# Token tiles loaded ahead of the modulation tiles, and the second in-projection tile lagging the first

## The chip, the cores and the metric

The kernel is one program on one NeuronCore of a Trainium2 chip. The metric is device time in microseconds (us) of one execution; what counts is the median of several executions. TensorE (PE) multiplies matrices, VectorE (DVE), ScalarE (ACT) and GpSimd (POOL) do the elementwise work, and SyncE (SP) issues nearly all DMA transfers. Each engine runs its own instructions in program order and waits on semaphores for the others.

## The reference, cut to what matters

One layer of a diffusion backbone: token mixing (latent attention beside a bidirectional state-space scan) and a feed-forward part, for 1024 latent and 256 prompt tokens of width 1024. The part touched here is the front of the layer:

```python
m = silu(cond) @ w_mod + b_mod                      # adaLN: 6 vectors of 1024, for latent and for prompt tokens
sh1, sc1, gt1, sh2, sc2, gt2 = split(m, 6)
h = rms_norm(x, g_pre_mix) * (1 + sc1) + sh1        # x is (1280, 1024)
proj = h @ w_in                                     # in-projection, cut into q, kv, k_rope, z, xbc, dt
```

Everything is float32; the large products are made of three passes (hi*hi, hi*lo, lo*hi) of rounded parts.

## The kernel before

The 1280 tokens are ten tiles of 128 (x0 to x9; x0 to x7 latent, x8 and x9 prompt). Transposed, h stands as 8 blocks k of 128 features by 1280 tokens, and the tokens are taken in three column blocks of 512, 512 and 256. Step n of 24 is one feature block of one column block: n = 0 to 7 for the first 512 tokens, 8 to 15 for the second, 16 to 23 for the prompt tokens.

`phase_front` runs these kinds of work through one hand-written order for each engine:

- **Modulation blocks** (`FirstMod`, k = 0 to 7): TensorE multiplies the conditioning with 1 MB of w_mod (`pe_product`, L252, 16 rows of the trace a block), ScalarE copies the row (`act_row`, L261), TensorE turns it to a column (`pe_turn`, L268), VectorE adds bias and gain (`dve_col`, L276 and L279). Only then are shift and scale of feature block k known. w_mod comes in halves of 512 KB (L243).
- **Norm of a token tile** (`NormStage`): ScalarE squares and sums (L211), VectorE takes the mean (L220), GpSimd raises it to -1/2 (L215), VectorE scales the tile (L225). The token tiles are 512 KB each (L205).
- **Step n** (`Turn`): TensorE transposes four (or two) token tiles (L164), ScalarE modulates (L175), VectorE makes the hi part (L182) and the lo part (L184). The last signals `h_ready`.
- **In-projection runs**: for step n each output tile m of w_in takes three matmuls (`split3`, L373 to L375) of 512 (or 256) columns. A "run" below is these three for one step and one output tile. Tile 0 holds the rotary key columns and dt ("rope"), tile 1 the first kv columns. The two tiles of w_in that come first are accumulated while h is still being made; all later tiles follow when h is complete.

In TensorE's order a modulation block k >= 2 is: product k, transposes of step k, the runs of step k-2 for tile 0 and for tile 1, turn of block k. From step 8 on it is transposes of step n and then both runs of step n-2. The first transposes of the second column block (n = 8) wait for x4 to x7 to be scaled; these four norms are spread over the modulation blocks 4 to 7 (`X_IN`), one each, in ScalarE's and VectorE's orders.

After step 23 comes `rope`: ScalarE copies halves of tile 0 (L757, L758), VectorE multiplies with the table (L1018 to L1020), and TensorE then does ten small transposes of dt (L1224) and the product `fold` (L1228), and goes on with the third tile of w_in. Tile t uses PSUM banks `bank(t)`; `used` counts finished tiles.

SyncE issues all loads from one queue in this order: cond, w_mod block 0, cols, const, x0 to x3, w_mod block 1, two tiles of w_in, blocks 2 to 4, then x4, block 5, x5, block 6, x6, block 7, x7, x8, x9, the rotary table, and what comes later.

## Time and profile before

| | |
|---|---|
| Median of 3 runs | 1706.19 us (1704.79 to 1706.74) |
| Profiled execution, its own time | 1708.22 us |
| Span of the profiled execution | 1706.4 us, mean granted clock 0.992 |
| TensorE busy | 1643.4 us (96% of the span) |
| TensorE idle before x0 to x3 are scaled | 7.18 us, until 16.82 |
| TensorE idle before x4 to x7 are scaled | 3.12 us, until 51.92 |
| TensorE idle before dt transposes and fold | 4.79 us, until 84.63 |
| Third in-projection tile begins | 89.86 us |

TensorE is busy nearly all the time, so a time is read at TensorE: what it waits for, and how fast it goes. A timeline row gives start, duration, engine, line, operation, output and inputs, and in brackets the idle time before it and what ended it.
### The profile page before, as it was taken

The numbers are of one execution on the slowest core, as the hardware profiler recorded it, in microseconds if no ns is written. First come the engines' busy times: TensorE is split into PE (matmuls) and PEld (weight loads), VectorE is DVE, ScalarE is ACT, GpSimd is POOL, SyncE is SP. The second block draws the span as 40 slices with busy tenths as digits, with TensorE's granted clock in tenths as the row PEclk, the third lists the DMA queues.
The fourth block names the chain that finished last, engine by engine and source line by source line (L and its number), as shares of the span: only waits on it lengthen the run. The fifth ranks groups of instructions, "written<-read, shape, count | busy, mean of one in ns | idle before, by whom it ended". The sixth has DMA issues, their size and how long they took to land. (4 is left out here: it accounts for less than half of the span.)

```text
span 1706.4 us, 24870 instructions
## 1 busy us (share of the span) xinstructions
PE 1643.4 (96%) x9786; PEld 1455.8 (85%) x9795; DVE 988.4 (58%) x1562; ACT 681.7 (40%) x1188; POOL 77.6 (5%) x116
## 2 busy tenths in 40 slices
PE   6899999999899999989999999999999999999997
PEld 4678778878788888878888999999999999888886
DVE  3634735258755646564588555455555555467788
ACT  3541112335544535453665333333333333434453
POOL 1011000024100000000010000000000000000011
PEclk9999999999999999999999999999999999999999
DMA  9233442013300000204321222222212215673355
GB/s 374 81 136 117 157 147 90 2 35 86 106 1 19 13 1 1 93 25 173 124 80 62 80 104 100 76 88 89 100 70 102 104 72 192 227 234 96 123 167 187
DMA packets 76292, 176.35 MB, mean 103 GB/s; under 512 B 10353, under 2 KB 26945, under 8 KB 74129
## 3 DMA queue, kind: packets, MB, share of 16 engines
q1 hardware_dynamic: 72080, 169.75, 28.4%
q0 software_dynamic: 4096, 5.01, 0.9%
q8 instruction: 79, 1.29, 0.3%
q14 instruction: 37, 0.30, 0.1%
HBM read 131.02 MB, written 43.70 MB: 102 GB/s over the span
## 5 line engine op out<-in xcount | busy, mean ns | idle before, releaser
L373 PE MATMUL psF<-gv,gu_ring 128*128 128x320 f32 x1224 | 379.3, 310 | 3.8 <-DVE gv L2645 3.1
L375 PE MATMUL psF<-gv,gu_ring 128*128 128x320 f32 x1224 | 378.9, 310 | 0.0
L374 PE MATMUL psF<-gv,gu_ring 128*128 128x320 f32 x1224 | 378.8, 310 | 0.0
L373 PEld LDWEIGHTS psF<-gv,gu_ring 128*128 128x128 f32 x1224 | 230.5, 188 | 4.7 <-issue 3.5
L374 PEld LDWEIGHTS psF<-gv,gu_ring 128*128 128x128 f32 x1224 | 230.4, 188 | 0.0
L375 PEld LDWEIGHTS psF<-gv,gu_ring 128*128 128x128 f32 x1224 | 230.4, 188 | 0.0
L373 PE MATMUL psF<-d_w_ring,d_hid_ring 128*128 128x512 f32 x360 | 140.2, 389 | 0.0
L374 PE MATMUL psF<-d_w_ring,d_hid_ring 128*128 128x512 f32 x360 | 140.1, 389 | 0.0
L375 PE MATMUL psF<-d_w_ring,d_hid_ring 128*128 128x512 f32 x360 | 140.1, 389 | 0.0
L373 PE MATMUL psP<-hT_hi,win_hi 128*128 128x512 f32 (+1 forms) x336 | 125.0, 372 | 3.1 <-DVE win_lo L907 1.6
L375 PE MATMUL psP<-hT_hi,win_lo 128*128 128x512 f32 (+1 forms) x336 | 120.6, 359 | 0.0
L374 PE MATMUL psP<-hT_lo,win_hi 128*128 128x512 f32 (+1 forms) x336 | 120.5, 359 | 0.0
L2445 ACT ACTIVATE hraw<-psF 128x320 f32<-128x320 f32 x130 | 56.7, 438 | 149.8 <-PE psF L375 148.5
L2695 DVE TENSOR_TENSOR hraw<-hraw,psF 128x320 f32<-128x320 f32 x132 | 63.3, 484 | 41.2 <-ACT hraw L2445 35.2
L1774 DVE TENSOR_TENSOR pt_lo<-psPT,pt_hi 128x512 fp32r<-128x512 f32 (+1 forms) x104 | 58.3, 581 | 40.7 <-ACT pt_hi L1650 40.7
L373 PEld LDWEIGHTS psF<-d_w_ring,d_hid_ring 128*128 128x128 f32 x360 | 67.6, 188 | 14.5 <-DVE hraw L2884 0.5
L374 PEld LDWEIGHTS psF<-d_w_ring,d_hid_ring 128*128 128x128 f32 x360 | 67.6, 188 | 14.1
L375 PEld LDWEIGHTS psF<-d_w_ring,d_hid_ring 128*128 128x128 f32 x360 | 67.6, 188 | 13.9
L2487 ACT ACTIVATE d_hid_ring<-d_hid 128x640 fp32r<-128x640 f32 x54 | 40.0, 741 | 98.2 <-PE psF L375 98.2
L2441 ACT ACTIVATE gu_ring<-raw_gu 128x512 fp32r<-128x512 f32 x65 | 40.9, 629 | 95.7 <-PE psF L375 95.7
L373 PEld LDWEIGHTS psP<-hT_hi,win_hi 128*128 128x128 f32 x336 | 64.3, 191 | 17.3 <-issue 6.5
L2752 DVE TENSOR_TENSOR d_hid_ring<-d_hid,d_hid_ring 128x640 fp32r<-128x640 f32 x54 | 44.4, 823 | 53.8 <-ACT d_hid_ring L2487 53.6
(434 smaller groups left out, 3391.1 us busy)
## 6 DMA issues: line engine op xcount, KB each, us to landing
hid_variants<-hraw SPq DMA_DIRECT2D x77, 320.0 KB, 2.2
d_hid<-hid_variants SPq DMA_DIRECT2D x58, 320.0 KB, 3.0
m_wring<-in_w_mod SPq DMA_DIRECT2D x16, 1024.0 KB, 4.9
d_b<-in_w_down SPq DMA_DIRECT2D x44, 256.0 KB, 4.4
win_raw<-in_w_in SPq DMA_DIRECT2D x18, 512.0 KB, 5.8
w_mod_staged<-in_w_mod SPq DMA_DIRECT2D x16, 512.0 KB, 14.7
d_hid_more<-hid_variants SPq DMA_DIRECT2D x19, 320.0 KB, 3.3
raw_gu<-in_w_gate SPq DMA_DIRECT2D x11, 512.0 KB, 3.7
```

The costliest lines, as they stand in the source:

```text
L373: pe.matmul(out, w_hi, x_hi, start=first, stop=False, skip_group_check=onto)
L374: pe.matmul(out, w_hi, x_lo, start=False, stop=False, skip_group_check=onto)
L375: return pe.matmul(out, w_lo, x_hi, start=False, stop=last, skip_group_check=onto)
L1774: dve.tensor_tensor(pt_lo[:, g[0]:g[-1] + 1, r:r + P], psPT[:, (g0 + i) % 2, 0:len(g), :], pt_hi[:, g[0]:g[-1] + 1, r:r + P].bitcast(F32), ...
L2441: act.activation(w_slot(q)[:, 0, :], block_of(r, n), ACT.Copy).then_inc(wv_hi, 1)
L2445: act.activation(dst[:, chunk(c)], psA(n, c), ACT.Copy).then_inc(copied, 1)
L2487: act.activation(ring_h(e, 0), hr[e % HR], ACT.Copy).then_inc(h_hi, 1)
L2695: dve.tensor_tensor(dst[:, chunk(c)], src[:, chunk(c)], bank(c), ALU.add).then_inc(added, 1)
L2752: dve.tensor_tensor(ring_h(e, 1), hr[e % HR], ring_h(e, 0).bitcast(F32), ALU.subtract).then_inc(h_lo, 1)
```

## The change

1. Loads (SyncE): cols, const and x0 to x3 go ahead of w_mod block 0; w_in's first tile follows block 0, its second follows block 2; x4 to x7 follow block 7. Nothing is added or taken out.
2. ScalarE and VectorE: the squares and scalings of x0 to x3 stand ahead of the first modulation block; the norm of x4 begins in block 7, those of x5 to x7 stand behind the modulation of step 7. x8 and x9 are one step later each (`X_LATER`).
3. TensorE: in the modulation blocks 2 to 7 tile 0 runs as before, one step each, and tile 1 starts at block 5 with step 0 (`LAG = 5`): blocks 2 to 4 hold one run instead of two. Behind block 7 stand five runs, then the transposes of step 8. From step 10 on each step has tile 0's run alone, but for four steps that also take one of tile 1 (`BESIDE`); tile 1's steps 12 to 23 stand at the end, behind tile 0's last run. No instruction stands in TensorE's first idle time.
4. Rope (VectorE): the two multiplications come first and the copy of the prompt's rotary columns last; the wait for ScalarE's second copy moves with it.

```diff
@@ -460,8 +460,9 @@
 
         turn = Turn(L, L.xn, turn_bank, conv[:, 0:1024].rearrange("p (a n) -> p a n", a=2), L.hT_hi, L.hT_lo, L.scale1,
                     L.mod[:, 0:KD, :])
-        X_IN = {4: 4, 5: 5, 6: 6, 7: 7}
-        X_LATER = {8: 8, 9: 9}
+        X_LATER = {9: 8, 10: 9}
+        LAG = 5
+        BESIDE = {13: (8,), 14: (9,), 15: (10,), 18: (11,)}
         cond_loaded, const_loaded, cond_ready = (L.sem(n) for n in ("cond_loaded", "const_loaded", "cond_ready"))
         loaded = [L.sem(f"win_loaded{i}") for i in range(2)]
         (hi_ready, lo_ready, used, act_read, dve_read, conv_ready, conv_read, dch, ach, mod_done, c_loaded, t_loaded,
@@ -563,19 +564,17 @@
                           L.dram["x_prompt"][(t - NT_LAT) * P:(t - NT_LAT + 1) * P, :], t)
 
             sp.dma_start(cond[:], L.dram["cond"]).then_inc(cond_loaded, 16)
-            first.load(sp, 0)
             sp.dma_start(L.cols[:], L.dram["cols"]).then_inc(const_loaded, 16)
             sp.dma_start(L.const[:], L.dram["const"]).then_inc(const_loaded, 16)
             for t in range(4):
                 x_load(t)
-            for k in range(1, KD):
+            for k in range(KD):
                 first.load(sp, k)
-                if k == 1:
+                if k == 0:
                     load(0)
+                elif k == 2:
                     load(1)
-                if k in X_IN:
-                    x_load(X_IN[k])
-            for t in range(8, NT):
+            for t in range(4, NT):
                 x_load(t)
             sp.dma_start(table[:], L.dram["rope_table_in"]).then_inc(t_loaded, 16)
             sp.dma_start(fold_in[:], L.dram["fold_in"]).then_inc(t_loaded, 16)
@@ -728,20 +727,19 @@
 
             act.wait_ge(cond_loaded, 16)
             act.activation(scond[:], cond[:], ACT.Silu).then_inc(cond_ready, 1)
-            first.act_row(act, 0)
             for t in range(4):
                 norm.act_square(act, t)
-            turn.act(act, 0, first.scaled)
-            first.act_row(act, 1)
-            split(0)
-            for k in range(2, KD + 1):
-                turn.act(act, k - 1, first.scaled)
+            for k in range(KD):
+                first.act_row(act, k)
+                if k == 0:
+                    split(0)
+                elif k == KD - 1:
+                    norm.act_square(act, 4)
+                turn.act(act, k, first.scaled)
                 if k == 2:
                     split(1)
-                if k < KD:
-                    first.act_row(act, k)
-                if k in X_IN:
-                    norm.act_square(act, X_IN[k])
+            for t in range(5, 8):
+                norm.act_square(act, t)
             for n in range(KD, 3 * KD):
                 if n in X_LATER:
                     norm.act_square(act, X_LATER[n])
@@ -977,23 +975,24 @@
             dve.tensor_copy(L.cond_q[:].rearrange("p k (g r) -> p (k g) r", g=2), across(scond[:], P // 8)
                             ).then_inc(cond_ready, 1)
             norm.dve_mean(dve, 0)
-            dve.wait_ge(const_loaded, 32)
-            first.dve_col(dve, 0)
             for t in range(1, 4):
                 norm.dve_mean(dve, t)
                 norm.dve_scale(dve, t - 1)
             norm.dve_scale(dve, 3)
-            turn.dve(dve, 0)
-            split(0)
-            for k in range(2, KD + 1):
-                first.dve_col(dve, k - 1)
-                turn.dve(dve, k - 1)
+            dve.wait_ge(const_loaded, 32)
+            for k in range(KD):
+                first.dve_col(dve, k)
+                if k == 0:
+                    split(0)
+                elif k == KD - 1:
+                    norm.dve_mean(dve, 4)
+                turn.dve(dve, k)
                 if k == 2:
                     split(1)
-                if k - 1 in X_IN:
-                    norm.dve_scale(dve, X_IN[k - 1])
-                if k in X_IN:
-                    norm.dve_mean(dve, X_IN[k])
+            for t in range(5, 8):
+                norm.dve_scale(dve, t - 1)
+                norm.dve_mean(dve, t)
+            norm.dve_scale(dve, 7)
             for n in range(KD, 3 * KD):
                 if n in X_LATER:
                     norm.dve_mean(dve, X_LATER[n])
@@ -1014,10 +1013,10 @@
                     dve.wait_ge(t_loaded, 32)
                     until(dve, m)
                     dve.wait_ge(swapped, 1)
+                    chain.mark(dve.tensor_tensor(conv[0:64, :], src[0:64, 0:T], table[0:64, :], ALU.mult))
+                    chain.mark(dve.tensor_tensor(conv[64:128, :], conv[64:128, :], table[64:128, :], ALU.mult))
                     dve.wait_ge(dt_copied, 1)
-                    chain.mark(dve.tensor_copy(rope_p[:], src[:, N_LAT:T]))
-                    chain.mark(dve.tensor_tensor(conv[0:64, :], src[0:64, 0:T], table[0:64, :], ALU.mult))
-                    chain.link(dve.tensor_tensor(conv[64:128, :], conv[64:128, :], table[64:128, :], ALU.mult))
+                    chain.link(dve.tensor_copy(rope_p[:], src[:, N_LAT:T]))
                     dve.sem_inc(dve_read, 1)
                 elif kind == "fold":
                     decays()
@@ -1174,40 +1173,55 @@
                     mod.pe_turn(pe, MOD_EARLY + n - 1)
                 mod.pe_product(pe, MOD_EARLY + n)
 
-            def first_tiles(n, which):
+            def first_tile(m, n):
 
                 b, k = turn.steps[n]
                 c0, w = BLOCKS[b]
                 pe.wait_ge(turn.h_ready, n + 1)
                 if n == 0:
-                    pe.wait_ge(lo_ready, which[-1] + 1)
+                    pe.wait_ge(lo_ready, m + 1)
                 if n == KD:
                     pe.wait_ge(first.row_ready, KD)
                 if n == 2 * KD:
                     pe.wait_ge(turn.modulated, 2 * KD)
-                for m in which:
-                    mm = split3(pe, bank(m)[:, b, :w], w_hi[:, m, k, :], w_lo[:, m, k, :], L.hT_hi[:, k, c0:c0 + w],
-                                L.hT_lo[:, k, c0:c0 + w], k == 0, k == KD - 1)
-                    if n == 3 * KD - 1:
-                        mm.then_inc(used, 1)
+                mm = split3(pe, bank(m)[:, b, :w], w_hi[:, m, k, :], w_lo[:, m, k, :], L.hT_hi[:, k, c0:c0 + w],
+                            L.hT_lo[:, k, c0:c0 + w], k == 0, k == KD - 1)
+                if n == 3 * KD - 1:
+                    mm.then_inc(used, 1)
 
             pe.wait_ge(cond_ready, 2)
             first.pe_product(pe, 0)
             pe.wait_ge(const_loaded, 32)
+            turn.pe(pe, 0, norm.xn_ready)
             first.pe_turn(pe, 0)
-            turn.pe(pe, 0, norm.xn_ready)
+            turn.pe(pe, 1, norm.xn_ready)
             for k in range(1, KD):
                 first.pe_product(pe, k)
-                turn.pe(pe, k, norm.xn_ready)
                 if k >= 2:
-                    first_tiles(k - 2, (0, 1))
+                    turn.pe(pe, k, norm.xn_ready)
+                    first_tile(0, k - 2)
+                if k >= LAG:
+                    first_tile(1, k - LAG)
                 first.pe_turn(pe, k)
-            for n in range(KD, 3 * KD + 2):
+            first_tile(0, KD - 2)
+            first_tile(1, KD - LAG)
+            first_tile(1, KD - LAG + 1)
+            first_tile(0, KD - 1)
+            first_tile(1, KD - LAG + 2)
+            turn.pe(pe, KD, norm.xn_ready)
+            first_tile(1, KD - LAG + 3)
+            turn.pe(pe, KD + 1, norm.xn_ready)
+            first_tile(1, KD - LAG + 4)
+            for n in range(KD + 2, 3 * KD + 2):
                 if n == 2 * KD:
                     pe.wait_ge(first.col_ready, KD)
                 if n < 3 * KD:
                     turn.pe(pe, n, norm.xn_ready)
-                first_tiles(n - 2, (0, 1))
+                first_tile(0, n - 2)
+                for late in BESIDE.get(n, ()):
+                    first_tile(1, late)
+            for n in range(KD + 4, 3 * KD):
+                first_tile(1, n)
             pe.wait_ge(turn.modulated, 3 * KD)
             mod_step(0)
             for m, (kind, i) in enumerate(SEQUENCE):
```

On ScalarE the four norms of x4 to x7 move; these are the rows from modulation block 5 to step 8 (L211 is a square, L261 a row copy, L175 a modulation). Before:

```order
17 L261 ACTIVATE m1_rows_80<-psP 128x256
18 L211 ACTIVATE n1_junk_81,n1_small<-xbcT 128x1024
19 L175 ACTIVATE conv_acc<-psP,mod,scale1 128x512
20 L261 ACTIVATE m1_rows_80<-m2_psM 128x256
21 L211 ACTIVATE n1_junk_81,n1_small<-xbcT 128x1024
22 L175 ACTIVATE conv_acc<-psP,mod,scale1 128x512
23 L261 ACTIVATE m1_rows_80<-psP 128x256
24 L211 ACTIVATE n1_junk_81,n1_small<-xbcT 128x1024
25 L175 ACTIVATE conv_acc<-psP,mod,scale1 128x512
```

The changed kernel has on ScalarE, from the same modulation block to the same step:

```order
16 L261 ACTIVATE m1_rows_80<-psP 128x256
17 L175 ACTIVATE conv_acc<-psP,mod,scale1 128x512
18 L261 ACTIVATE m1_rows_80<-m2_psM 128x256
19 L175 ACTIVATE conv_acc<-psP,mod,scale1 128x512
20 L261 ACTIVATE m1_rows_80<-psP 128x256
21 L211 ACTIVATE n1_junk_81,n1_small<-xbcT 128x1024
22 L175 ACTIVATE conv_acc<-psP,mod,scale1 128x512
23 L211 ACTIVATE n1_junk_81,n1_small<-xbcT 128x1024 x3
24 L175 ACTIVATE conv_acc<-psP,mod,scale1 128x512
```

The squares of x4, x5 and x6 have left the modulation blocks; three squares now stand together between the modulation of step 7 and that of step 8.

On TensorE modulation block 2 loses its second run (L252 is the product, L164 transposes, L373 to L375 a run, L268 the turn); these rows go from the end of that block's first run to block 3's product, and blocks 3 and 4 lose theirs alike:

```order
 L374 MATMUL psP<-hT_lo,win_hi 128x512
 L375 MATMUL psP<-hT_hi,win_lo 128x512
-L373 MATMUL psP<-hT_hi,win_hi 128x512
-L374 MATMUL psP<-hT_lo,win_hi 128x512
-L375 MATMUL psP<-hT_hi,win_lo 128x512
 L268 MATMUL m_psC<-const,m_rows 128x2 x2
 L252 MATMUL psP<-w_mod_staged,cond_q 32x256 x8
```

The three rows with a minus are tile 1's run of step 0, which now stands in block 5.

At TensorE's end of the front the changed kernel has, behind tile 0's last run (rows 146 to 148), tile 1's runs of steps 12 to 23, of which the first and the last are shown, and then the first modulation step of the next phase (L325), dt's transposes and fold:

```order
148 L375 MATMUL psP<-hT_hi,win_lo 128x256
149 L373 MATMUL psP<-hT_hi,win_hi 128x512
150 L374 MATMUL psP<-hT_lo,win_hi 128x512
151 L375 MATMUL psP<-hT_hi,win_lo 128x512
...
182 L373 MATMUL psP<-hT_hi,win_hi 128x256
183 L374 MATMUL psP<-hT_lo,win_hi 128x256
184 L375 MATMUL psP<-hT_hi,win_lo 128x256
185 L325 MATMUL m2_psM<-m2_wring,cond_q_79 32x256 x8
186 L1238 MATMUL m2_psC<-const,xbcT 128x16 x10
187 L1242 MATMUL psP<-conv_acc,fold_in 128x512 x2
```

Before, tile 0's last run stood one run ahead of L325; now twelve runs stand between them.

## Rows read from the trace of the kernel before

**Rows 1.** Stretches: length, busy us (count) by engine, PEclk, DMA share, GB/s.

```profile
30.00:35.00 5.00, 5.00 (x28) 3.38 (x20) 1.12 (x2) 1.15 (x2) 0.00 (x0) 1.00 1.00 400
50.00:55.00 5.00, 3.08 (x10) 2.47 (x11) 3.25 (x7) 2.86 (x6) 0.55 (x1) 0.73 0.26 106
85.00:90.00 5.00, 5.00 (x16) 2.81 (x15) 1.78 (x4) 0.00 (x0) 0.00 (x0) 0.52 0.65 229
```

**Rows 2.** Timeline of TensorE, first 36 us: start, us, instruction [idle before].

```profile
17.87 1.94 PE L252 MATMUL psP<-w_mod_staged,cond_q 128*32 128x256 f32 x16
...
26.01 0.76 PE L373 MATMUL psP<-hT_hi,win_hi 128*128 128x512 f32 x1 [1.60 <-DVE win_lo L907]
...
28.71 0.85 PE L268 MATMUL m_psC<-const,m_rows 128*128 128x2 f32 x4
29.48 1.93 PE L252 MATMUL psP<-w_mod_staged,cond_q 128*32 128x256 f32 x16
31.35 1.11 PE L164 MATMUL psP<-const,xbcT 128*128 128x128 f32 x4
32.11 0.78 PE L373 MATMUL psP<-hT_hi,win_hi 128*128 128x512 f32 x1
...
35.45 1.07 PE L252 MATMUL m_psM<-w_mod_staged,cond_q 128*32 128x256 f32 x16
```

**Rows 3.** Timeline of TensorE, end of modulation blocks 5 to 7, step 8.

```profile
41.66 0.50 PE L268 MATMUL m_psC<-const,m_rows 128*128 128x2 f32 x4
42.09 1.07 PE L252 MATMUL m_psM<-w_mod_staged,cond_q 128*32 128x256 f32 x16
43.09 0.66 PE L164 MATMUL psP<-const,xbcT 128*128 128x128 f32 x4
43.50 0.48 PE L373 MATMUL psP<-hT_hi,win_hi 128*128 128x512 f32 x1
...
44.98 0.50 PE L268 MATMUL m_psC<-const,m_rows 128*128 128x2 f32 x4
...
48.30 0.50 PE L268 MATMUL m_psC<-const,m_rows 128*128 128x2 f32 x4
51.92 0.80 PE L164 MATMUL psP<-const,xbcT 128*128 128x128 f32 x4 [3.12 <-DVE xbcT L225]
```

**Rows 4.** Timeline of VectorE and GpSimd, norm of x7 and step 7.

```profile
48.45 0.14 DVE L220 TENSOR_SCALAR n_small<-n_small 128x1 f32<-128x1 f32 x1
48.68 0.55 POOL L215 TENSOR_TENSOR n_small<-n_small 128x1 f32<-128x1 f32 x1 [2.77 <-DVE n_small L220]
...
50.04 0.43 DVE L182 CAST hT_hi<-conv_acc 128x512 fp32r<-128x512 f32 x1 [0.85 <-ACT conv_acc L175]
50.50 0.69 DVE L184 TENSOR_TENSOR hT_lo<-conv_acc,hT_hi 128x512 fp32r<-128x512 f32 x1
51.11 0.75 DVE L225 TENSOR_SCALAR xbcT<-xbcT,n_small 128x1024 f32<-128x1024 f32 x1
```

**Rows 5.** Timeline of ScalarE and TensorE, rope and fold.

```profile
78.57 1.23 ACT L757 ACTIVATE conv_acc<-psP 64x1280 f32<-64x1280 f32 x1 [1.55 <-PE psP L375]
...
84.63 1.25 PE L1224 MATMUL m_psC<-const,xbcT 16*128 16x16 f32 x10 [4.79 <-DVEq L1021]
85.81 4.40 PE L1228 MATMUL psP<-conv_acc,fold_in 128*128 128x512 f32 x6
89.86 0.58 PE L373 MATMUL psP<-hT_hi,win_hi 128*128 128x512 f32 x1
```

**Rows 6.** One tile's DMA issues in a window: duration ns, start; time to landing.

```profile
L205 SPq DMA_DIRECT2D xbcT<-in_x_sample x1: 495/495/495, 4.5 to 4.5; - x1
...
DMA to landing us min/median/max: 9.0/9.0/9.0
...
L243 SPq DMA_DIRECT2D w_mod_staged<-in_w_mod x2: 648/793/938, 5.1 to 6.1; - x2
...
DMA to landing us min/median/max: 9.8/9.9/10.1
```

## Prediction, made before the changed kernel ran

> **What bounds the kernel now.** I read the page first: TensorE is busy nearly all of the span, so time is lost or won only where TensorE stands still or runs slowly. Then the table of stretches over the front of the layer, which the change touches, then TensorE's timeline there, and last the other engines' timelines where TensorE's rows name them.
>
> The stretches show two things. The granted clock is given as 0.73 at 50 to 55 us and 0.52 at 85 to 90 us: the engine falls to its lower level of 1.2 GHz behind an idle time [rows 1]. And 30 to 35 us is given as 1.00, which the timeline contradicts: two runs (six matmuls) take 28.71 - 26.01 = 2.70 us there [rows 2] against 44.98 - 43.50 = 1.48 us later [rows 3]. So TensorE starts low and reaches 2.4 GHz shortly before 35.45, where a product takes 1.07 us instead of 1.93 [rows 2]. The prices of a modulation block's parts, from start to start:
>
> - low: product 31.35 - 29.48 = 1.87, transposes 32.11 - 31.35 = 0.76, two runs 2.70, turn 29.48 - 28.71 = 0.77 [rows 2]; one run alone half of 2.70 and 0.05 for its slower first matmul, 1.40 (an estimate);
> - full: turn 42.09 - 41.66 = 0.43, product 43.09 - 42.09 = 1.00, transposes 0.41, two runs 1.48 [rows 3]; one run 0.78 (an estimate made alike). A block is 44.98 - 41.66 = 3.32.
>
> After block 7 (48.30 + 0.43 = 48.73) TensorE waits 3.12 us until x4 to x7 are scaled, and starts step 8 at 51.92 [rows 3]; VectorE had to do step 7 before it could scale x7, at 51.11 [rows 4]. At the end it waits 4.79 us for rope and does the dt transposes and fold at the low level; the third tile begins at 89.86 [rows 5]. From there on nothing in the program's order changes, so I take the start of the third tile as the change's whole effect.
>
> On the clock a rule of the Trainium skill helps to choose between column and row: "TensorE: Matmul & The Clock Gate", Part 1, "What's actually happening", says that the throttled state is the default and that activity lifts it. By the column TensorE would run at full clock from the start, its long early rows would be inherent and no order could shorten them: the sum below would come to the late case, 1712.6 us. By the rule it is 1701.6. The rows side with the rule.
>
> **The change, step by step.**
>
> *Start.* Product 0 now waits for cond, cols, const, x0 to x3 and w_mod block 0, the very bytes that were in front of x3's end before. That landed at 4.54 + 9.0 = 13.6 us [rows 6], so product 0 starts at 13.6. Block 1 landed in halves 1.3 us apart (5.1 + 9.8 and 6.1 + 10.1) [rows 6]; with w_in's first tile between, it lands at 13.6 + 3 x 1.3 = 17.5, just in time. x0 to x3 land 1 MB earlier than before and are scaled by then, so TensorE's old wait for them goes; the wait for block 0 stands in its place.
>
> *Blocks 0 to 7 at the low level.* 13.6 + product 1.87 + transposes 0.76 + turn 0.77 + transposes 0.76 + product 1.87 = 19.6. Now nothing stands between product 1 and its turn, so TensorE waits for ScalarE's copy of the row. No row here prices that; L182's 0.43 for twice the columns [rows 4] and the product's tail of 0.07 bound it by 0 and 0.8; I take 0.6. Turn: 21.0. Blocks 2 to 4 hold one run, 1.87 + 0.76 + 1.40 + 0.77 = 4.80 each: 25.8, 30.6, 35.4. Blocks 5 to 7 hold two, 6.10 each: 41.5, 47.6, 53.7. Before, the same point was 48.73, with three runs more done. So all hangs on when the clock rises.
>
> *The rise.* Before, TensorE's last idle time ended at 26.01 and the level was full by 35.45, 9.4 us later [rows 2]. The third rise: 0.52 over 85 to 90 us means 4.8 us of low level, so it came at 89.8, 5.2 us after work resumed at 84.63 [rows 1, 5]. In the new order the last idle ends at 20.2, which puts the rise between 25.4 and 29.6. I take 29.6, the row with the same kind of work. Block 3 began at 25.8, so 0.23 of its run and its turn are left: 0.55 at full clock, 30.15. Block 4: 1.00 + 0.41 + 0.78 + 0.43 = 2.62, 32.8. Blocks 5 to 7: 3 x 3.32, 42.7. With the rise at 25.4 it is 40.8.
>
> *The wait for x4 to x7.* It doesn't go, it grows. Before, VectorE scaled the last of the four 51.11 - 48.73 = 2.38 us after block 7 [rows 3, 4]. Now it scales the first of them then, and three follow, each a mean, GpSimd's power and a scaling that wait for one another: 0.23 + 0.55 + 0.75 = 1.53 [rows 4]. 2.38 + 3 x 1.53 + 0.75 + 0.1 = 7.8 from block 7 to step 8, against 51.92 - 48.73 = 3.19: step 8 at 50.5. The five runs put there cover 3.5 us of it; about 4 us of idle time stay, and the clock falls again, as it did behind 3.12 us. Bounds of this term: 7.0, if ScalarE's squares run well ahead, and 8.5.
>
> *From step 8 to the third tile.* Before: 89.86 - 51.92 = 37.94 [rows 3, 5]. Two runs of step 6 and 7 are already done: - 1.48. Rope: ScalarE's and VectorE's chain takes 84.63 - 78.57 = 6.1 us [rows 5], less 1.2 since the second copy no longer stands ahead of the multiplications; behind tile 0's last run stand twelve runs of tile 1, 4 x 0.74 + 8 x 0.36 = 5.8 (half as many columns in the eight, an estimate), and a modulation step. The 4.79 us of idle time go. If that cover failed by a late step, at most those 4.79 come back. Without the idle time the clock stays up: fold, 89.86 - 85.81 = 4.05 at the low level, halves: - 2.0. Against that, steps with one run leave VectorE no slack: it needs 0.46 + 0.69 = 1.15 a step [rows 4], TensorE 0.41 + 0.78 = 1.19. The norms of x8 and x9 now push in, 2 x (0.14 + 0.75) = 1.8, and the shorter prompt steps lose some 0.1 each over eight steps: + 2.6, bounds 0 (the runs put beside steps 13 to 18 catch up all) and 4.8 (none). The lower level behind the longer idle time holds over one-run steps: + 0.5, bounds 0 and 3. Together 37.94 - 1.48 - 4.79 - 2.0 + 2.6 + 0.5 = 32.8; third tile at 50.5 + 32.8 = 83.3.
>
> SyncE's moved loads cost nothing further: x7 has the same bytes in front of it as before, and all tiles of x are there before their squares come up.
>
> **The sum.** 89.86 - 83.3 = 6.6 us earlier. The profiled execution's own time is 1708.22, so 1701.6 us. That is 2.03 above the median of the runs shown. If the whole of that is profiling, the median would be 1699.6; if it is how late the clock rose in this one execution, 1701.6 stands. I keep 1701.6.
>
> **The rivals.**
>
> *The clock rises late, at the place in the program where it did before.* Before, it rose as the second pair of runs ended. The new order's second pair ends in block 6: 41.5 + 2.63 + 2.70 = 46.8. Then block 7 ends at 46.8 + 0.43 + 3.32 = 50.6, 7.9 later than forecast: 1709.5 us, or 1707.5 if the 2.03 come off. For it: from 17.87 on TensorE did products and transposes with little idle time, and was still low at 26.01 [rows 2]. Against it: the third rise came with no such pair.
>
> *The clock doesn't rise in the modulation blocks at all (slower).* Fewer runs in blocks 2 to 4, and a start only at 13.6, leave all eight blocks at the low level: block 7 ends at 53.7, 11.0 later, 1712.6 us (1710.6). It decides if product 7, at 47.6, still takes 1.9 us. For it: at 48.73 before, 13 us had already been run at full clock; against it: that TensorE is gapless from 20.2.
>
> *The gain is lost to VectorE.* If steps 8 to 23 go at VectorE's pace throughout (4.8 instead of 2.6) and the clock stays low for 3 us more there, the third tile comes 4.7 later: 1706.3, no change. For it: 1.15 against 1.19 is no margin. Against it: four steps get a second run.
>
> **How the numbers follow.** Forecast 0.53, late rise 0.22, no rise 0.12, lost to VectorE 0.13. The forecast's own range is 1698.5 (early rise, offset off) to 1704. About 0.2% (3.4 us) is what a measurement of this kernel can tell from no change: faster is below 1702.8, slower above 1709.6. The forecast gives faster 0.43 and same 0.10; the late rise same 0.14 and slower 0.08; no rise slower 0.10, same 0.02; the third rival same 0.12, faster 0.01. Sum: faster 0.44, same 0.38, slower 0.18. The range leaves out the no-rise case and half of the late rise's upper end: 1698.5 to 1709.5.
>
> **What would show it.** Product 0 starts near 13.6 and the transposes of step 0 follow it without idle time. The products' rows turn from 1.9 to 1.07 us: at block 3 or 4 in my forecast, at block 7 in the late case. Block 7's turn ends near 42.7. Before step 8 there is an idle time of about 4 us that ends with VectorE's scaling of x7. No idle time stands before the dt transposes, and fold takes half as long. I am wrong if product 5 is still at the low level, if step 8 waits much less or more than 7.8 us behind block 7, or if TensorE waits more than 4 us in steps 8 to 23 together.

## The result, and the profile after

The changed kernel takes 1696.8 us (median of 4 runs, 1695.9 to 1698.5), the kernel before 1706.5 beside it (4 runs, 1704.8 to 1709.1): a ratio of 0.9943, 95% interval 0.9928 to 0.9959. It is faster, by more than forecast, and the time lies below the range. On two other chips the medians were 1697.5 against 1704.1 (ratio 0.9963, 0.9950 to 0.9977) and 1697.2 against 1704.2 (0.9958, 0.9943 to 0.9972). The profiled execution of the changed kernel took 1697.26 us, its span is 1695.4.

TensorE's timeline of the changed kernel (start, us, instruction, idle time before it and what ended it):

```profile
13.97 1.94 PE L252 MATMUL m_psM<-w_mod_staged,cond_q 128*32 128x256 f32 x16 [13.97 <-DMA w_mod_staged<-in_w_mod]
...
18.00 1.07 PE L252 MATMUL psP<-w_mod_staged,cond_q 128*32 128x256 f32 x16
19.57 0.61 PE L268 MATMUL m_psC<-const,m_rows 128*128 128x2 f32 x4 [0.50 <-ACT m_rows L261]
...
24.13 1.07 PE L252 MATMUL psP<-w_mod_staged,cond_q 128*32 128x256 f32 x16 [1.13 <-DMA w_mod_staged<-in_w_mod]
...
39.46 0.48 PE L373 MATMUL psP<-hT_hi,win_hi 128*128 128x512 f32 x1
...
47.14 0.66 PE L164 MATMUL psP<-const,xbcT 128*128 128x128 f32 x4 [3.42 <-DVE xbcT L225]
...
48.48 1.05 PE L164 MATMUL psP<-const,xbcT 128*128 128x128 f32 x4
...
75.65 0.78 PE L1238 MATMUL m_psC<-const,xbcT 16*128 16x16 f32 x10
76.36 2.42 PE L1242 MATMUL psP<-conv_acc,fold_in 128*128 128x512 f32 x6
78.43 0.58 PE L373 MATMUL psP<-hT_hi,win_hi 128*128 128x512 f32 x1
```

- Product 0 at 13.97 still takes 1.94 us, product 1 at 18.00 takes 1.07: the clock rose in between, 4 us at most after TensorE's first work. Before, product 3 at 29.48 was still low [rows 2]. TensorE then runs ahead of the loads: it waits 1.13 us for w_mod block 3.
- Block 7 ends at 39.46, where the first of the five runs behind it starts (48.73 before, [rows 3]); step 8 follows 7.68 us later, behind 3.42 us of idle time.
- No idle time stands before the dt transposes, fold takes 78.43 - 76.36 = 2.07 us instead of 4.05 [rows 5], and the third tile starts at 78.43 instead of 89.86: 11.4 us earlier, and the own time is 10.96 us shorter.

VectorE's timeline of the changed kernel, the scaling of x7 and rope:

```profile
46.33 0.75 DVE L225 TENSOR_SCALAR xbcT<-xbcT,n_small 128x1024 f32<-128x1024 f32 x1 [0.66 <-POOL n_small L215]
...
72.07 1.49 DVE L1017 TENSOR_TENSOR conv_acc<-conv_acc,dtT 64x1280 f32<-64x1280 f32 x1
73.59 0.42 DVE L1019 COPY rope_prompt<-psP 128x256 f32<-128x256 f32 x1
```

Step 8 waits for the scaling of x7, as before. Rope is done at 74.0, 1.6 us before TensorE comes to the dt transposes.

The stretches of the changed kernel (us, busy us of TensorE and count, granted clock, DMA share, GB/s); [rows 1] has 0.73 at 50 to 55 and 0.52 at 85 to 90:

```profile
20.00:25.00 5.00, 3.75 (x45) 1.00 1.03 411
45.00:50.00 5.00, 2.86 (x13) 0.81 1.02 411
75.00:80.00 5.00, 5.00 (x38) 1.00 0.74 272
```

Of the two low stretches of before, the one behind step 8's wait is still there, earlier; the one in fold is gone.

### The profile page after: what moved, and what is told of

It reads as the page before. It is cut to its first block and busy times, and to the rows that moved or that the text cites. A ratio compares the mean times of both kernels' runs of the same rounds, so it can differ in the third digit from the quotient of the medians.

```text
span 1695.4 us, 24882 instructions
## 1 busy us (share of the span) xinstructions
PE 1635.9 (96%) x9795; PEld 1450.6 (86%) x9795; DVE 988.7 (58%) x1562; ACT 682.1 (40%) x1188; POOL 77.7 (5%) x116
## 5 line engine op out<-in xcount | busy, mean ns | idle before, releaser
L373 PE MATMUL psF<-gv,gu_ring 128*128 128x320 f32 x1224 | 379.3, 310 | 3.8 <-DVE gv L2659 3.1
L375 PE MATMUL psF<-gv,gu_ring 128*128 128x320 f32 x1224 | 378.8, 309 | 0.0
L373 PEld LDWEIGHTS psF<-gv,gu_ring 128*128 128x128 f32 x1224 | 230.5, 188 | 4.7 <-issue 3.6
L375 PEld LDWEIGHTS psF<-gv,gu_ring 128*128 128x128 f32 x1224 | 230.4, 188 | 0.0
L373 PE MATMUL psF<-d_w_ring,d_hid_ring 128*128 128x512 f32 x360 | 140.2, 389 | 0.0
L375 PE MATMUL psF<-d_w_ring,d_hid_ring 128*128 128x512 f32 x360 | 140.0, 389 | 0.0
L373 PE MATMUL psP<-hT_hi,win_hi 128*128 128x512 f32 (+1 forms) x336 | 124.2, 370 | 2.7 <-DVEq L1064 1.5
L375 PE MATMUL psP<-hT_hi,win_lo 128*128 128x512 f32 (+1 forms) x336 | 119.6, 356 | 0.0
L373 PEld LDWEIGHTS psF<-d_w_ring,d_hid_ring 128*128 128x128 f32 x360 | 67.6, 188 | 14.3 <-DVE hraw L2898 0.5
L375 PEld LDWEIGHTS psF<-d_w_ring,d_hid_ring 128*128 128x128 f32 x360 | 67.6, 188 | 14.1
L373 PEld LDWEIGHTS psP<-hT_hi,win_hi 128*128 128x128 f32 x336 | 63.8, 190 | 17.6 <-issue 4.6
```

What stands on the lines that cost most here:

```text
L373: pe.matmul(out, w_hi, x_hi, start=first, stop=False, skip_group_check=onto)
L375: return pe.matmul(out, w_lo, x_hi, start=False, stop=last, skip_group_check=onto)
```

## The experiments

Ratios are to the kernel before, run on the same chip, with 95% intervals. Experiments that were run once, for their trace, stand in the text alone.

| Kernel | median, us | before, us | ratio |
|---|---|---|---|
| lag alone | 1694.0 (5 runs) | 1704.5 (23) | 0.9936 (0.9923 to 0.9950) |
| lag alone, again | 1694.6 (6) | 1704.2 (11) | 0.9942 (0.9929 to 0.9955) |
| changed kernel, again | 1697.5 (5) | 1704.1 (24) | 0.9963 (0.9950 to 0.9977) |
| changed kernel, third time | 1697.2 (6) | 1704.2 (11) | 0.9958 (0.9943 to 0.9972) |
| late runs only from step 8 | 1697.5 (6) | 1704.2 (11) | 0.9962 (0.9948 to 0.9976) |
| lag in the blocks only | 1701.6 (12) | 1704.5 (23) | 0.9984 (0.9974 to 0.9994) |
| loads, lag of 3 in the blocks only | 1704.6 (11) | 1704.5 (23) | 1.0000 (0.9991 to 1.0008) |
| block 0 first | 1697.4 (6) | 1704.5 (23) | 0.9955 (0.9941 to 0.9969) |
| clock raised early, before | 1702.7 (11) | 1704.1 (24) | 0.9992 (0.9983 to 1.0001) |
| matmuls ahead, changed kernel | 1697.2 (10) | 1704.1 (24) | 0.9962 (0.9950 to 0.9975) |
| norm earlier, changed kernel | 1697.1 (9) | 1704.1 (24) | 0.9962 (0.9948 to 0.9975) |
| lag alone, x4 to x7 later | 1694.9 (6) | 1704.2 (11) | 0.9943 (0.9929 to 0.9957) |

### Which part wins: the lag

**The lag alone.** The kernel before with the changed kernel's order of runs; loads, norms and rope as before.

```
-                    first_tiles(k - 2, (0, 1))
+                    first_tile(0, k - 2)
+                if k >= LAG:
+                    first_tile(1, k - LAG)
...
-                first_tiles(n - 2, (0, 1))
+                first_tile(0, n - 2)
+                for late in BESIDE.get(n, ()):
+                    first_tile(1, late)
```

> The kernel before with the second tile's lag alone; loads, norms and rope stay as before. Theory A (the changed kernel wins 4.8 us ahead of step 8 through the moved loads, which let TensorE reach 2.4 GHz at 17.4 us, and 6.6 us behind it through the lag, whose twelve late runs cover rope): products stay at 1.9 us up to about 35 us as before, the wait for x4 to x7 stays near 3 us, the third tile follows step 8 by about 31.3 us instead of 37.94; about 6 us faster than before, 1700 to 1701. Theory B (the order of the runs alone does it, the loads give nothing): within 1 us of the changed kernel, 1696 to 1698, since w_mod's last block lands 38.6 us into the span and what TensorE gains before that is lost again.

Measured 1694.0: better than either theory, and under the changed kernel's medians on other chips. TensorE's timeline:

```profile
42.15 0.50 PE L268 MATMUL m_psC<-const,m_rows 128*128 128x2 f32 x4
...
46.60 0.60 PE L164 MATMUL psP<-const,xbcT 128*128 128x128 f32 x4
...
76.86 0.58 PE L373 MATMUL psP<-hT_hi,win_hi 128*128 128x512 f32 x1
```

The row at 46.60, step 8's transposes, has no bracket: the five runs behind block 7 cover the wait for x4 to x7, because those tiles are normed inside the blocks as before. The third tile follows 30.3 us later (31.3 to 31.8 in the changed kernel, whose clock falls behind its wait). Since the two kernels had been compared across chips, both were run on one:

> The kernel before with the lag alone, once more, beside the changed kernel on the same chip. Theory M (the moved loads cost: they make block 7 end 3.1 us earlier, but x4 to x7 are then scaled only behind it, TensorE waits 3.4 us for them and its clock falls once more): 1.5 to 3 us faster than the changed kernel, its step 8 without idle time. Rival (the two agree and the first comparison was across chips): within 0.8 us.

> The changed kernel a third time, as the partner of the kernel with the lag alone. Step 8 waits 3.4 us, low level for some us behind it, rise between 17 and 25 us: 1696.5 to 1698, ratio to before 0.9950 to 0.9965.

1694.6 (1692.8 to 1695.4) against 1697.2 (1695.2 to 1698.0): theory M holds, the moved loads, with the norms that moved with them, cost 2.6 us on top of the lag. The traces put it into the front: the third tile starts at 76.86 and 76.36 in the two profiled executions of the lag alone, at 78.43, 80.89 and 78.92 in those of the changed kernel.

**The lag in the blocks only.** The changed kernel, both tiles together from step 8 on.

```
-                for late in BESIDE.get(n, ()):
-                    first_tile(1, late)
-            for n in range(KD + 4, 3 * KD):
-                first_tile(1, n)
+                first_tile(1, n - 2)
```

> The changed kernel with its lag in the modulation blocks, but from step 8 on both tiles run together, so no run is kept back for rope. Theory A: TensorE waits for rope again, some 3 to 5 us, its clock falls, fold takes 4 us instead of 2; step 8 stays at 47.1 and the third tile moves from 78.4 to about 84.3: 1702 to 1703. Rival (VectorE holds the one-run steps back, so that what rope's cover wins is paid in the steps): TensorE's small waits in steps 8 to 23 vanish and the steps get shorter by as much; within 2 us of the changed kernel.

TensorE's timeline:

```profile
48.14 1.12 PE L164 MATMUL psP<-const,xbcT 128*128 128x128 f32 x4 [3.43 <-DVE xbcT L225]
...
79.51 1.24 PE L1235 MATMUL m_psC<-const,xbcT 16*128 16x16 f32 x10 [3.66 <-DVEq L1020]
80.68 4.43 PE L1239 MATMUL psP<-conv_acc,fold_in 128*128 128x512 f32 x6
84.75 0.59 PE L373 MATMUL psP<-hT_hi,win_hi 128*128 128x512 f32 x1
```

Rope's wait is back (3.66 us) and fold is low again (84.75 - 80.68 = 4.07 us). The third tile stands at 84.75 where about 84.3 was expected, and the time is 1701.6 where 1702 to 1703 was; the rival falls. The wait is 1.1 us shorter than the 4.79 of before [rows 5]: that much, to judge by these two traces, rope's new order gives where no runs cover it.

**The late runs only.** The kernel with the lag alone, but with both tiles together up to step 7, the late runs from step 8 on.

```
-        LAG = 5
+        LAG = 2
...
-            first_tile(1, KD - LAG + 4)
+            for n in (KD, KD + 1):
+                turn.pe(pe, n, norm.xn_ready)
+                first_tile(0, n - 2)
+                first_tile(1, n - 2)
```

> The kernel before with both tiles together in the modulation blocks and up to step 7, and the second tile's late runs only from step 8 on. Theory: this is the part that covers rope (4.79 us of idle time and fold at the low level, 2.0 us, less some 1.7 us for VectorE in the one-run steps), 5 us faster than before; the 3.1 us wait before step 8 stays, as only the lag in the blocks covers that. Rival (the cover needs the runs kept back in the blocks too): under 3 us.

TensorE's timeline:

```profile
48.05 1.12 PE L164 MATMUL psP<-const,xbcT 128*128 128x128 f32 x4 [3.12 <-DVE xbcT L225]
...
78.49 0.78 PE L1235 MATMUL m_psC<-const,xbcT 16*128 16x16 f32 x10
...
81.27 0.58 PE L373 MATMUL psP<-hT_hi,win_hi 128*128 128x512 f32 x1
```

The 3.12 us before step 8 are kept and rope's wait is gone; the third tile follows step 8 by 33.2 us instead of 37.94 [rows 3, 5]. The median is 6.7 us under before (4.1 to 8.9 by the interval), where 5 was expected: this part alone is not told from the whole change (1697.2).

### What the loads do

**Loads with a lag of 3 in the blocks only.** The kernel with the lag in the blocks only, and:

```
-        LAG = 5
+        LAG = 3
...
-            first_tile(1, KD - LAG)
-            first_tile(1, KD - LAG + 1)
+            first_tile(1, KD - 3)
+            first_tile(1, KD - 2)
```

> The changed kernel's loads and norms, but the second tile only three steps behind the first in the modulation blocks, and both tiles together from step 8 on. Theory A: blocks 3 and 4 hold one run more, which takes TensorE's 1.13 us wait for w_mod block 3 in part; block 7 ends 0.5 to 1.4 us later than 39.46, step 8 follows it by the same 7.7 us, since that is the norms' chain and not TensorE's; the third tile 36 to 37 us after step 8: 1702.5 to 1704.5, so that the loads alone keep 2 to 4 of the 10 us. Rival (the loads alone win nothing, as the wait before step 8 only grows): 1706, as before.

Measured as before, 1.0000 (1704.6 us beside 1704.5; the rival had said 1706): the rival is right. In TensorE's timeline block 7 ends at 43.78, step 8 follows 7.68 us later as in the changed kernel, and rope's wait is kept:

```profile
51.46 2.64 PE L164 MATMUL psP<-const,xbcT 128*128 128x128 f32 x12 [3.44 <-DVE xbcT L225]
...
80.76 1.24 PE L1233 MATMUL m_psC<-const,xbcT 16*128 16x16 f32 x10 [3.67 <-DVEq L1020]
...
86.01 0.71 PE L373 MATMUL psP<-hT_hi,win_hi 128*128 128x512 f32 x1
```

The moved loads were not run without any lag; this kernel is the nearest to it.

**Block 0 first.** The changed kernel, w_mod block 0 again loaded ahead of the constants.

```
             sp.dma_start(cond[:], L.dram["cond"]).then_inc(cond_loaded, 16)
+            first.load(sp, 0)
...
-                first.load(sp, k)
+                if k > 0:
+                    first.load(sp, k)
```

> The changed kernel with w_mod block 0 loaded ahead of the constants and the token tiles again, so product 0 stands alone near 6 us and TensorE waits for x0 to x3 until about 16.8 us, as in the kernel before. Theory A1 (the clock rises some microseconds into the gapless stretch, wherever that begins): products are full from 20 to 24 us, block 7 ends 0 to 1.5 us later, 1697 to 1698.5. Rival A2 (the lone product with an idle time behind it is what kept the level low until 35 us before): products stay at 1.9 us until 30 us or later, block 7 ends 5 us or more later: 1702 or more.

TensorE's timeline: the transposes of step 0 wait for x0 to x3 as before, product 1 is low, product 2 full:

```profile
16.52 1.09 PE L164 MATMUL psP<-const,xbcT 128*128 128x128 f32 x4 [8.38 <-DVE xbcT L225]
...
19.14 1.94 PE L252 MATMUL psP<-w_mod_staged,cond_q 128*32 128x256 f32 x16
...
22.12 1.07 PE L252 MATMUL m_psM<-w_mod_staged,cond_q 128*32 128x256 f32 x16
```

1697.4 us, so A1: in this execution the idle time behind a lone product did not keep the level low, and with product 0 back at its early place the kernel is as fast as the changed one (1696.8 to 1697.5 on other chips). Two of the executions of the kernel before, below, have that idle time too and were full by 21.00 and 21.73.

**The norms earlier.** The changed kernel with the square of x5 ahead of step 7, and each mean ahead of the scaling before it.

```
                     norm.act_square(act, 4)
+                    norm.act_square(act, 5)
...
-            for t in range(5, 8):
+            for t in range(6, 8):
                 norm.act_square(act, t)
...
             for t in range(5, 8):
+                norm.dve_mean(dve, t)
                 norm.dve_scale(dve, t - 1)
-                norm.dve_mean(dve, t)
```

> The changed kernel with the square of x5 ahead of step 7 on ScalarE and each mean of x5 to x7 ahead of the scaling before it on VectorE, so that GpSimd's power runs beside a scaling. Theory: the wait before step 8 (3.42 us) is this chain and nothing else; its pace falls from 1.48 to 1.25 us a tile (the square) and it begins one tile earlier, so x7 is scaled at about 44.7 us instead of 47.0, step 8 starts 2 us earlier, and the clock may stay up behind it: 2 to 3 us faster than the changed kernel. Rival (another wait takes its place, step 7 on ScalarE comes late behind the square of x5): under 0.7 us faster.

TensorE's timeline:

```profile
39.29 0.50 PE L268 MATMUL m_psC<-const,m_rows 128*128 128x2 f32 x4
...
46.17 0.66 PE L164 MATMUL psP<-const,xbcT 128*128 128x128 f32 x4 [2.28 <-DVE xbcT L225]
...
47.41 1.05 PE L164 MATMUL psP<-const,xbcT 128*128 128x128 f32 x4
```

The wait shrinks by 1.1 us (2.28 for 3.42), half of what was expected, the clock falls all the same, and the time (1697.1, runs from 1693.4 to 1701.2) is not told from the changed kernel's: the rival's forecast, and too wide a spread to settle a gain of 1 us.

**The lag alone, x4 to x7 one block later.** Against the kernel with the lag alone:

```
-        X_IN = {4: 4, 5: 5, 6: 6, 7: 7}
+        X_IN = {5: 4, 6: 5, 7: 6, 8: 7}
...
-            for t in range(8, NT):
+            for t in range(7, NT):
...
+            norm.dve_scale(dve, 7)
```

> The lag alone, with x4 to x7 each loaded and scaled one modulation block later, so w_mod blocks 5 to 7 come 1.3 us earlier, between the loads of before and those of the changed kernel. Theory M: block 7 ends about 1.2 us earlier than with the lag alone, x7 is scaled 44.5 to 45.5 us into the span, which the five runs still cover but for 0.5 us: 0.5 to 1.2 us faster than the lag alone. Rival (any later scaling shows as idle time before step 8 at once): as fast or up to 1.5 us slower.

TensorE's timeline:

```profile
40.46 0.50 PE L268 MATMUL m_psC<-const,m_rows 128*128 128x2 f32 x4
...
45.55 0.66 PE L164 MATMUL psP<-const,xbcT 128*128 128x128 f32 x4 [0.48 <-DVE xbcT L225]
```

The trace does what theory M says (block 7's turn stands at 40.46, with the lag alone at 42.15 and 41.62; 0.48 us of idle time appear), but the median, 1694.9, is as with the lag alone. So the rival's price (as fast) is what was measured; a gain of 1 us is not to be had from it, or not to be seen.

**Rope's old order** in the changed kernel, the copy of the prompt columns first again (run once):

```
+                    dve.wait_ge(dt_copied, 1)
+                    chain.mark(dve.tensor_copy(rope_p[:], src[:, N_LAT:T]))
                     chain.mark(dve.tensor_tensor(conv[0:64, :], src[0:64, 0:T], table[0:64, :], ALU.mult))
-                    chain.mark(dve.tensor_tensor(conv[64:128, :], conv[64:128, :], table[64:128, :], ALU.mult))
-                    dve.wait_ge(dt_copied, 1)
-                    chain.link(dve.tensor_copy(rope_p[:], src[:, N_LAT:T]))
+                    chain.link(dve.tensor_tensor(conv[64:128, :], conv[64:128, :], table[64:128, :], ALU.mult))
```

> The changed kernel with VectorE's old order in rope, the copy of the prompt columns (0.42 us) ahead of the two multiplications, which then wait for ScalarE's second copy (1.23 us). Theory: nothing, since rope's multiplications ended 1.6 us before TensorE came to the dt transposes; they now end 1.1 us later, at about 75.1 for 75.65, and no idle time stands before the dt transposes. Rival (rope's order is what ended the wait): 0.5 to 1.2 us of idle time there, and the clock low in fold.

VectorE's timeline has the last multiplication at 74.23 for 1.49 us, so it ends at 75.7:

```profile
72.38 0.42 DVE L1017 COPY rope_prompt<-psP 128x256 f32<-128x256 f32 x1 [3.38 <-ACT xbcT L756]
...
74.23 1.49 DVE L1019 TENSOR_TENSOR conv_acc<-conv_acc,dtT 64x1280 f32<-64x1280 f32 x1
```

TensorE comes to the dt transposes at 76.21, without idle time. Its time was 1696.1 us. The change in rope is worth nothing that this trace shows in this kernel; the late runs are the cover.

### What the rise of the clock is worth

**Three more executions of the kernel before**, and more of the changed kernel.

> The kernel before again, unchanged, for its trace. Its 47 runs beside the experiments lay between 1700.9 and 1708.2 us with a median near 1704.3, and the execution that the prediction was read from took 1708.22. Theory L (where the clock rises in the blocks differs from execution to execution, and 35.2 us was a late one): the rise comes somewhere between 17 and 35 us, block 7 ends between 43 and 49 us with it, and the own time goes along, 1701 to 1708. Rival (the rise belongs to this order of the program): 35 us again, within 1 us, and the spread comes from later stretches.

> The kernel before once more. Theory L: another place of the rise than in the last look; the end of block 7 moves with it by up to 0.4 us for each us of the rise. Rival: 35 us.

> The kernel before a third time. Theory L and the rival as for the first look. Of the late stretches: the sum from the third tile to the end differs by up to 3 us between executions, as it did from 1615.0 to 1618.4 us over the kernels so far, by low levels of the clock behind idle times that all have.

> The changed kernel once more, unchanged, beside a run of the kernel before on the same chip. The kernels so far reached the full clock at 16.5 to 24.8 us. Theory A (the rise at 17.4 us was what the gain over the forecast came from, and it is this order's): 17 to 18 us again, ratio to before 0.994. Rival (where the rise comes differs from execution to execution, and costs little as the blocks then wait for w_mod): another place of the rise, up to 21, and the same time within 0.1%.

| Execution | first products of 1.07 us | block 7 ends | step 8 | third tile | own time | rest |
|---|---|---|---|---|---|---|
| before, first (the one of the prediction) | 35.45 | 48.73 | 51.92 | 89.86 | 1708.22 | 1618.36 |
| before, second | 27.61 | 44.22 | 47.41 | 85.40 | 1706.85 | 1621.45 |
| before, third | 21.00, low again 28.60 | 45.70 | 48.89 | 86.87 | 1705.89 | 1619.02 |
| before, fourth | 21.73, low again 28.16 | 47.46 | 50.65 | 88.62 | 1706.56 | 1617.94 |
| changed, first | 18.00 | 39.46 | 47.14 | 78.43 | 1697.26 | 1618.83 |
| changed, second | 25.81 | 41.43 | 49.12 | 80.89 | 1697.76 | 1616.87 |
| changed, third | 21.02 | 39.43 | 47.12 | 78.92 | 1696.07 | 1617.15 |

("Rest" is own time less the start of the third tile; block 7 ends 0.43 us, in the changed kernel 0.36 us, after its turn starts.) The fourth execution of before, TensorE's timeline:

```profile
21.73 1.07 PE L252 MATMUL m_psM<-w_mod_staged,cond_q 128*32 128x256 f32 x16 [0.80 <-DMA w_mod_staged<-in_w_mod]
...
25.84 0.47 PE L373 MATMUL psP<-hT_hi,win_hi 128*128 128x512 f32 x1 [2.45 <-DVE win_lo L907]
...
28.16 1.93 PE L252 MATMUL psP<-w_mod_staged,cond_q 128*32 128x256 f32 x16
...
34.18 1.07 PE L252 MATMUL m_psM<-w_mod_staged,cond_q 128*32 128x256 f32 x16
```

Theory L holds for the rise: one program rose once before 21 us and once after 34. In its fourth execution the clock was up by product 2, TensorE stood idle for 2.45 us, the first run behind that was still full (0.47), product 3 was low, and product 4 full again. The own time does not simply follow, though, as theory L had it: the second execution has the third tile 4.5 us earlier than the first profile and takes 1.4 us less, since its rest is 3.1 us longer. The changed kernel's first two executions differ by 2.5 us at the third tile and by 0.5 in the end, which is what the rival to theory A said. The changed kernel's second and third execution, TensorE's timeline, of each the first full product, and of the third product 1 and the turn behind it:

```profile
25.81 1.07 PE L252 MATMUL psP<-w_mod_staged,cond_q 128*32 128x256 f32 x16
```

```profile
18.31 1.66 PE L252 MATMUL psP<-w_mod_staged,cond_q 128*32 128x256 f32 x16
20.48 0.61 PE L268 MATMUL m_psC<-const,m_rows 128*128 128x2 f32 x4 [0.51 <-ACT m_rows L261]
21.02 1.07 PE L252 MATMUL m_psM<-w_mod_staged,cond_q 128*32 128x256 f32 x16
```

Late stretches show where differences in the rest come from (columns as above). The second execution of before:

```profile
750.00:775.00 25.00, 21.11 (x109) 0.86 0.43 148
900.00:920.00 20.00, 16.18 (x97) 0.91 0.22 79
```

The kernel with the late runs only, whose rest is 1696.04 - 81.27 = 1614.8 us:

```profile
750.00:775.00 25.00, 22.40 (x114) 1.00 0.42 148
900.00:920.00 20.00, 17.55 (x120) 1.00 0.15 54
```

In the one the granted clock is 0.86 and 0.91 there, in the other 1.00, and no part of the change touches these places.

**The clock raised early in the kernel before**, by matmuls that nothing reads, behind turn 0:

```
+            pe.wait_ge(ip_consts, 3)
+            for _ in range(20):
+                pe.matmul(psP[:, 1, 0, 0:P], L.ones[:], L.ones[:], start=True, stop=True)
```

> The kernel before with 20 matmuls of 128x128 more, whose result nothing reads, in TensorE's idle time between turn 0 and the first transposes, so that the clock is up when product 1 starts. Theory A (the late rise at 35 us is what the kernel before lost): products of 1.07 us from product 1 on, blocks at the pace of w_mod's landings, the last at 38.6 us, so block 7 ends near 42 us instead of 48.7, and the third tile moves up by 5 to 7 us: 1699 to 1701. Rival B (the order of the runs matters and not the rise; kernels without the late runs stand where before stands though they rose at 24.8 us): at most 2 us faster than before.

TensorE's timeline:

```profile
9.68 6.70 PE L1200 MATMUL psP<-ones 128*128 128x128 f32 x40
...
17.18 1.07 PE L252 MATMUL psP<-w_mod_staged,cond_q 128*32 128x256 f32 x16
...
42.50 0.50 PE L268 MATMUL m_psC<-const,m_rows 128*128 128x2 f32 x4
46.12 0.65 PE L164 MATMUL psP<-const,xbcT 128*128 128x128 f32 x4 [3.11 <-DVE xbcT L225]
77.25 1.25 PE L1227 MATMUL m_psC<-const,xbcT 16*128 16x16 f32 x10 [4.79 <-DVEq L1021]
```

Every product is full from 17.18 on and block 7 ends at 42.9, as theory A had it; but the median is only 1.4 us under before (interval from 2.9 faster to 0.2 slower). So what before loses in the median by a late rise is 2.9 us at most by this interval, and both waits (3.11, 4.79) stay. B is right on the time.

**Such matmuls ahead of product 0 in the changed kernel**, 32 of them:

> The changed kernel with 32 such matmuls ahead of product 0, so that TensorE is at full clock from the first product. The products from 2 on already wait for w_mod (1.13 us ahead of product 3, which landed at 24.09 us). Theory B (the landings set the pace, the rise no longer matters): product 0 is 0.9 us shorter and all of it comes back as waits; block 7 ends at 39.1 to 39.5 us, no change within 0.6 us. Rival A: 2 to 3 us faster, one for each of the parts that were slow.

TensorE's timeline:

```profile
13.71 1.94 PE L252 MATMUL m_psM<-w_mod_staged,cond_q 128*32 128x256 f32 x16 [2.49 <-DMA w_mod_staged<-in_w_mod]
...
18.16 1.07 PE L252 MATMUL psP<-w_mod_staged,cond_q 128*32 128x256 f32 x16 [0.38 <-DMA w_mod_staged<-in_w_mod]
...
24.75 1.07 PE L252 MATMUL psP<-w_mod_staged,cond_q 128*32 128x256 f32 x16 [1.33 <-DMA w_mod_staged<-in_w_mod]
```

They ended 2.49 us too soon and product 0 was low again, so a full clock from the first product was not tested. Product 1 was full and TensorE waited for w_mod ahead of products 1 to 3 (0.38, 0.38 and 1.33 us); the median is 1697.2, as without them.

## Why the prediction was wrong

The direction, the places and the larger terms were right, the number 4.8 us too high. By its own steps, with the means of the three executions of the changed kernel in the table (1697.0 us):

- *Start*: product 0 at 13.6; measured 13.7 to 14.0. The wait for ScalarE's copy, 0.6, was 0.50. Right.
- *The rise*: here the prediction failed. "I take 29.6, the row with the same kind of work": the first full product stands at 18.0, 21.0 and 25.8, twice well before the lower bound of 25.4 and once at it, and block 7 ended at 40.1 in the mean instead of 42.7. **2.6 us** of the error. The step counted the rise from the end of the last idle time (20.2 in the forecast) and added 5.2 or 9.4 us. In two of the three executions the clock rose before that idle time had ended: in the first product 1 was full at 18.00 and the idle time ended at 19.57; in the third product 1 took 1.66 us from 18.31, between 1.94 at the low and 1.07 at the full level, and the idle time ended at 20.48. Both counts came from one execution; the table shows that they are a draw. The four executions of before have 21.0 to 35.45 for the same program. What sets the moment stays open. For the execution that rose at about 25 the sum's lower bound, 40.8, was near (41.4): the price of each part was right, the moment was not. The Trainium skill ("TensorE: Matmul & The Clock Gate", Part 1, "What's actually happening") says that the monitor which sets the clock is free-running and does not start anew with a kernel, so that the place of the transition varies by 500 ns either way. A place that varies fits these rows; the size doesn't: 14 us lie between the earliest and the latest of before.
- That the blocks are then paced by w_mod's landing (1.13 us before product 3) was not foreseen. It bounds what an early rise can give: with the first full product at 18.00 and at 21.02 block 7 ended alike, at 39.46 and 39.43.
- *The wait for x4 to x7*: 7.8 forecast, 7.68 to 7.69 measured, with 3.42 us idle before step 8 and the clock low behind it. Right.
- *Step 8 to the third tile*: 32.8 forecast, 31.6 in the mean. The removed parts (1.48, 4.79, 2.0) hold; "+ 2.6" for VectorE and "+ 0.5" for the clock came to 31.6 - 29.67 = 1.9 together. **1.2 us** of the error. Nearly 0.5 of it is a part that the prediction put at nothing: the dt transposes, which take 76.36 - 75.65 = 0.71 us at the full clock instead of 85.81 - 84.63 = 1.18 [rows 5]; the two terms proper came to some 2.4 for 3.1. TensorE's waits in the one-run steps of the profiled execution are 0.33, 0.29 and 0.22 us; how the 2.4 divide between VectorE and the clock was not separated. "Less 1.2" for rope's order was not needed.
- *From the third tile on nothing changes*: 1617.6 in the mean for 1618.36, **0.7 us**. This base too was one execution's; over all kernels it lay between 1614.8 and 1621.5.

2.6 + 0.1 + 1.2 + 0.7 = 4.6, the whole of 1701.6 - 1697.0. The forecast gain of 6.6 us is near the 6.6 and 7.1 us measured on the two other chips, but that is luck: two errors meet, a profiled execution of before with the latest rise of the four, and terms taken too dear. The doubt about the 2.03 us between the profiled execution and the median was answered as the runs bear it out: the profiled executions of the experiments lie on both sides of their medians (up to 1.8 us above and 1.5 below), so profiling adds no such amount, and the rise was late in that one execution. What went wrong is that the same execution's 9.4 us were then carried into the new order as its forecast. (Where the prediction calls 1712.6 us "the late case", it is its case without a rise; the late case is 1709.5.)

Of the rivals, late rise and no rise did not come: in none of the three executions was product 5 low. Lost to VectorE did not come either, with 0.8 to 1.2 us of waits in the steps. One thing that no case named decided how good the change is: one part of it works against the rest. By medians on one chip the late runs win 6.7 us, the lag in the blocks a further 3.0, and the moved loads give 2.6 of them back. The runs behind the last two numbers hardly overlap (1692.8 to 1695.4 with the lag alone, 1696.0 to 1699.8 with the late runs only, 1695.2 to 1698.0 in the changed kernel). That the loss comes by the norms of x4 to x7, which now stand behind block 7, is read from the traces: the idle time before step 8 is 3.42 us in the changed kernel and none with the lag alone. The loads and the engines' norm orders were moved together, so which of the two it is was not separated.

## What to carry to other kernels

Where the clock rises in one profile is one draw: read two or three executions before a term of several us is hung on it, and take the base from them too. A load that is moved forward moves another one back; count what the tile that now comes late makes wait, and try each half of a change alone. Work kept back to cover a late wait was the part that paid here, since it took the idle time and the low clock behind it together.

The kernel with the lag alone beats both: 0.9942 (0.9929 to 0.9955) of before, 2.6 us under the changed kernel on the same chip.

## What the runs showed of the hardware

- One and the same program had its first product at 2.4 GHz (1.07 us) between 21.00 and 35.45 us in four executions, and in two of them lost it again (product 3 at 1.93 us in the fourth, at 1.58 in the third) before it was full for the rest of the blocks.
- From 16.82 to 24.41 us (26.01 less 1.60, [rows 2]) in the first profile of before TensorE had work without a break and stayed low; in the first profile of the changed kernel only 4 us of the same products, transposes and turns stand before the rise (13.97 to 18.00). What decides it in a given execution stays open.
- Executions on one chip spread by up to 7.3 us for the kernel before (1700.1 to 1707.4), by 1.5 to 2.8 for the changed kernel and the lag alone, but by 7.8 for the changed kernel with the norms earlier (1693.4 to 1701.2) and by 9.9 for it with matmuls ahead (1692.8 to 1702.7). Late stretches with a granted clock of 0.86 to 1.00 are one source; whether they are all of it was not tried.
